# One layer of attention and SwiGLU on 8 cores: the last LayerNorm's first segment is scaled early and centred by TensorE, and four weight pieces ahead of the end are loaded one by one

## The diff under test

1. `loads_of` makes single loads from `SINGLES` = 4 pieces ahead of the e pieces on. These are d9.0 to d9.3, which went in two pairs.
2. Segment 0 is scaled as soon as its sum is final: DVE multiplies it by -1 and by the negated gain, behind the statistics of that segment, into `y_row`. ACT's L402 and POOL's L310 are gone.
3. The mean is taken off by PE: ACT scales the identity by the mean (`mean_ident`, 128x128), and a new `center_first` at the end of PE's program puts the scaled segment (times identity) and the negated gain (times `mean_ident`) into one sum in PSUM bank 2. DVE's last instruction on segment 0 reads that bank.
4. ACT makes `mean_ident` ahead of the standard deviation, not behind it.

```diff
 def loads_of(stream):
     loads, i = [], 0
+    near_end = len(stream) - sum(p.kind == "e" for p in stream) - SINGLES
     while i < len(stream):
-        count = 1 if stream[i].kind == "e" else 2
+        count = 1 if i >= near_end else 2
...
-            pool.wait_ge(gain_turned, 1)
-            pool.wait_ge(act_centered, 1)
-            nc.gpsimd.tensor_tensor(y_row[:, COLS[0]], y_row[:, COLS[0]], ln2[:, 0, COLS[0]], ALU.mult)\
-              .then_inc(pool_centered, 1)
...
+            act.wait_ge(meanvar_made, 2)
+            nc.scalar.activation(mean_ident[:, :], ident[:, :], ACT.Identity, scale=meanvar[:, 0:1])\
+              .then_inc(mean_ident_made, 1)
             deviation(1)
-            act.wait_ge(x1_tr, 2)
-            nc.scalar.activation(y_row[:, COLS[0]], ps[:, SEGMENTS[0].bank, 0:SEGMENTS[0].width], ACT.Identity,
-                                 bias=meanvar[:, 0:1], scale=-1.0).then_inc(act_centered, 1)
...
                     nc.vector.bn_stats(stats[:, m, :], ps[:, segment.bank, 0:segment.width]).then_inc(stat_made, 1)
+                    if which and m == 0:
+                        dve.wait_ge(gain_turned, 1)
+                        dve.wait_ge(x1_tr, 2)
+                        nc.vector.scalar_tensor_tensor(out=y_row[:, COLS[0]], in0=ps[:, segment.bank, 0:segment.width],
+                                                       scalar=-1.0, in1=ln2[:, 0, COLS[0]], op0=ALU.mult,
+                                                       op1=ALU.mult).then_inc(first_gained, 1)
...
                     if n == 0:
-                        dve.wait_ge(pool_centered, 1)
+                        dve.wait_ge(first_centered, 1)
+                        gained_row = ps[:, GAINED_BANK, 0:SEGMENTS[0].width]
...
+            def center_first():
+                gained_row = ps[:, GAINED_BANK, 0:SEGMENTS[0].width]
+                pe.wait_ge(first_gained, 1)
+                nc.tensor.matmul(gained_row, ident[:, :], y_row[:, COLS[0]], start=True, stop=False)
+                pe.wait_ge(mean_ident_made, 1)
+                nc.tensor.matmul(gained_row, mean_ident[:, :], ln2[:, 0, COLS[0]], start=False,
+                                 stop=True).then_inc(first_centered, 1)
```

More of the change, by code:

```diff
@@ L37 @@
 END_BLOCKS = (2, 1, 2)
+SINGLES = 4
 Load = namedtuple("Load", "first count")
@@ L116, in trunk_rows @@
     SPREADS = 4
+    GAINED_BANK = 2
     AT = [0]
@@ L147, in trunk_rows @@
         meanvar = sb("meanvar", [P, 2])
+        mean_ident = sb("mean_ident", [P, P])
         std = sb("std", [P, 1])
@@ L245, in trunk_rows @@
         centered = sem("centered")
-        act_centered = sem("act_centered")
-        pool_centered = sem("pool_centered")
+        first_gained = sem("first_gained")
+        mean_ident_made = sem("mean_ident_made")
+        first_centered = sem("first_centered")
         out_made = sem("out_made")
@@ L537, in layer_norm_2 @@
                     if n == 0:
-                        dve.wait_ge(pool_centered, 1)
+                        dve.wait_ge(first_centered, 1)
+                        gained_row = ps[:, GAINED_BANK, 0:SEGMENTS[0].width]
                     else:
                         dve.wait_ge(centered, n)
-                    nc.vector.scalar_tensor_tensor(out=y_row[:, COLS[n]], in0=y_row[:, COLS[n]],
-                                                   scalar=rstd[:, :], in1=ln2[:, 1, COLS[n]], op0=ALU.mult,
+                        gained_row = y_row[:, COLS[n]]
+                    nc.vector.scalar_tensor_tensor(out=y_row[:, COLS[n]], in0=gained_row, scalar=rstd[:, :],
+                                                   in1=ln2[:, 1, COLS[n]], op0=ALU.mult,
                                                    op1=ALU.add).then_inc(out_made, 1)
@@ L761, in _ @@
                     residual(x1_cols, SEGMENTS)
+            center_first()
 def kernel(**inputs):
```

## The computation

```python
y = swa_sink_attention(x, a_w_in[j], a_sinks[j], a_w_out[j])
x = layer_norm(DEEPNORM_ALPHA * x + y, ln_g[i, 0], ln_b[i, 0])
x = layer_norm(DEEPNORM_ALPHA * x + swiglu_ffn(x, ffn_w_gate_up[i], ffn_w_down[i]), ln_g[i, 1], ln_b[i, 1])

def layer_norm(x, g, b):
    xf = x.astype(jnp.float32)
    mu = xf.mean(-1, keepdims=True)
    var = jnp.square(xf - mu).mean(-1, keepdims=True)
    return ((xf - mu) * lax.rsqrt(var + LN_EPS) * g + b).astype(x.dtype)
```

## Where the time went without the edit

| what | value |
|---|---|
| time, median of 3 runs | 535.28 us (535.16 to 535.72) |
| profiled execution's own time | 534.84 us |
| its span, slowest core (1) | 532.7 us |
| spans of the 8 cores | 529.3 to 532.7 us |
| PE busy | 418.1 us (78%) |
| DVE, ACT, POOL busy | 36.0, 32.4, 24.8 us |
| moved by DMA | 178.66 MB, mean 335 GB/s |

### One profiled run, no edit

The page is one execution under the profiler, slowest core; times in us unless marked ns, Lnnn a source line. Parts: engine busy times, 40 slices in busy tenths (PEclk is TensorE's granted clock), DMA queues, the critical chain, the costliest instruction groups (busy, mean ns, idle before and its releaser), DMA issues.

```text
span 532.7 us, 4176 instructions; the slowest of 8 cores (529.3 to 532.7 us)
## 1 busy us (share of the span) xinstructions
PE 418.1 (78%) x1820; PEld 153.1 (29%) x1820; DVE 36.0 (7%) x114; ACT 32.4 (6%) x81; POOL 24.8 (5%) x43
## 2 busy tenths in 40 slices
PE   5899989976786796878978877757677767688694
PEld 1343435422221351322323222213122122132141
DVE  2000314104000000000000000000000000000004
ACT  0000233200010000000000000000000000000010
POOL 7810000000000000000000000000000000000000
PEclk9999999988898888777777779898998898987876
DMA  8999999999999999999999999999999999999992
GB/s 260 338 346 344 335 348 334 349 342 349 338 346 346 346 344 347 342 346 346 344 340 347 346 348 343 351 344 342 351 341 341 342 341 351 343 347 352 342 329 84
DMA packets 13705, 178.66 MB, mean 335 GB/s; under 512 B 1524, under 2 KB 1780, under 8 KB 3064
## 3 DMA queue, kind: packets, MB, share of 16 engines
q1 hardware_dynamic: 13536, 178.32, 96.9%
q10 hardware_dynamic: 152, 0.08, 0.1%
HBM read 177.87 MB, written 0.52 MB: 335 GB/s over the span
## 4 chain that ended last, share of the span: by engine, by line
DMA 95%; PE 3%; DVE 1%; issue 0%; SPq 0%; DVEq 0%
DMA raw<-in_w_rows 95%; PE ps L607 2%; PE ps L585 1%; PE ps L595 1%; DVE y_row L541 0%; DVE y_row L530 0%; DVEq L130 0%; SPq L264 0%; SPq L263 0%; DVE stats L475 0%; DVE meanvar L478 0%; DVE stats L471 0%; SPq L274 0%; DVE rstd L484 0%
## 5 line engine op out<-in xcount | busy, mean ns | idle before, releaser
L585 PE MATMUL ps<-raw,x1t 128*64 128x512 f32 x704 | 198.6, 716 | 64.0 <-DMA raw<-in_w_rows 63.6
L585 PEld LDWEIGHTS ps<-raw,x1t 128*64 128x64 f32 x704 | 57.3, 160 | 196.7 <-issue 117.4
L595 PE MATMUL ps<-raw,hm 128*64 128x384 f32 (+2 forms) x480 | 88.7, 521 | 26.1 <-DMA raw<-in_w_rows 26.0
L595 PEld LDWEIGHTS ps<-raw,hm 128*64 128x64 f32 x480 | 36.6, 154 | 85.0 <-issue 76.1
L595 PE MATMUL ps<-raw,o_cols 128*64 128x512 f32 x128 | 31.8, 626 | 4.0 <-DMA raw<-in_w_rows 4.0
L508 DVE TENSOR_TENSOR hm<-sg,ps 128x256 f32<-128x256 f32 x11 | 4.6, 421 | 375.0 <-ACT sg L377 375.0
L585 PE MATMUL ps<-raw,head 128*64 128x512 f32 x128 | 29.4, 598 | 0.0
L370 ACT ACTIVATE gu_rows<-ps 128x512 f32<-128x512 f32 x11 | 6.6, 597 | 323.9 <-PE ps L585 323.9
L310 POOL TENSOR_TENSOR y_row<-y_row,ln 128x384 f32<-128x384 f32 x1 | 1.0, 992 | 498.1 <-ACT y_row L402 498.1
L305 POOL TENSOR_SCALAR bias<-head 64x192 f32<-64x192 f32 x32 | 21.9, 684 | 4.8 <-DMA head<-in_head 2.3
L570 PE MATMUL ps<-raw 128*128 128x512 f32 x32 | 16.5, 663 | 5.0 <-DMA raw<-in_w_rows 5.0
(11 more groups left out here) (72 smaller groups left out, 110.1 us busy)
## 6 DMA issues: line engine op xcount, KB each, us to landing
raw<-in_w_rows SPq DMA_DIRECT2D x82, 2048.0 KB, 24.4
raw<-in_w_rows SPq DMA_DIRECT2D x4, 512.0 KB, 21.5
raw<-in_w_rows SPq DMA_DIRECT2D x2, 768.0 KB, 21.3
raw<-in_x_halo SPq DMA_DIRECT2D x1, 1024.0 KB, 7.7
head<-in_head SPq DMA_DIRECT2D x1, 632.0 KB, 4.2
raw<-in_w_rows SPq DMA_DIRECT2D x2, 256.0 KB, 22.0
out_rows<-y_row SPq DMA_DIRECT2D x1, 256.0 KB, 2.2
out_rows<-y_row SPq DMA_DIRECT2D x1, 192.0 KB, 2.3
```

The lines of the kernel that those rows point to most:

```text
L585: step = nc.tensor.matmul(ps[half(h), bank, :], lhs(piece.part, b), slot[:, columns(2 * b + h)], start=first, stop=last)
L595: step = nc.tensor.matmul(ps[half(h), bank, 0:width], lhs, slot[:, cols], start=first, stop=last)
```

## Timing with the edit

The edit hardly moved the run time (-0.25%).

The changed kernel takes 534.41 us (median of 10 runs, 533.46 to 535.22) against 535.48 for the kernel before in the same runs (10, 535.16 to 536.92). The ratio, of means, is 0.9975, 95% interval 0.9965 to 0.9986: faster by 0.25% (0.20% by the medians), forecast 0.20%.

A forecast was written before the change was run, and what follows sets the result against it. Weight transfer bounds 95% of the span, so only work behind the last loads can shrink. Single loads (0.39 to 0.55 us) plus LayerNorm (0.6) give about 1.05 us: 535.28 to 534.2 us, range 533.5 to 535.3.

The forecast's parts named there:

- POOL held DVE, 0.6 us: Last LayerNorm: POOL's multiply lengthens DVE's 512-column last step; without it 1336 ns becomes about 750, saving 0.6 us.
- The cover of the added work: Last LayerNorm: scaling (0.6 us), `mean_ident` (0.35) and two centring matmuls (0.85 each at clock 0.81) hide behind other work.
- Rival 2: Last LayerNorm: second centring matmul comes late, DVE waits for PE and the gain is eaten; 534.8 us, chance 0.06.
- The floor set by the last e1 load, 2.4 us: End of e pieces: PE can end no earlier than about 2.4 us behind the last e1 load's landing.
- The 0.39 to 0.55 us of single loads: Last d and e pieces: single d loads let PE end 0.39 us earlier on core 0, 0.55 on core 1.
- all of the slowest cores gain: Chain's end: the three slowest cores stand within 0.5 us, so a gain counts only where all have it.
- rival 3: Last weight pieces: single loads bring nothing, since PE waits for late e loads with pairs too; 534.7 us, chance 0.13.
- the flow of the smaller loads: Last weight loads: smaller transfers flow no more slowly, costed at nothing; at worst 0.4 us lost.
- the time beyond the span: Execution time beyond the slowest core's span: left unchanged when the forecast carried the span's gain over to the time.
- rival 1: Last e pieces: PE falls to half clock while waiting for single pieces; 536.0 us, or some 539 throughout; chance 0.06 together.
- rival 4: Last pieces: single loads bring more, waits for e loads absorbing a half-clock stretch, up to 1.8 us; 533.5, chance 0.18.
- rival 5: Load queue: two more loads under way fill it and delay the transfers themselves by 3.3 us; 537.5 us, chance 0.04.

The follow-up runs named there:

- the slowed PE: Extra matmul a quarter as wide behind each of the 12 last pieces, added to the changed kernel: with pairs 547.97 us (1.0020), with single loads 545.55 us (0.9976).

## Review

### Why the prediction was right, point by point

- **POOL held DVE, 0.6 us: shown.** 1336 to 750 ns in the trace; POOL put back without the rest brings 0.43 of it. Together with the next two points the last LayerNorm is shorter by 0.59 us: DVE's last step starts 2.90 us behind the start of centring in before and 2.31 after, on every core.
- **The cover of the added work: shown.** `mean_ident` took 0.40 us (0.35 estimated), the scaling 0.54 (0.6) in DVE's wait, and DVE never waited for PE. The size of one term was off: PE's second matmul took 1.08 us at clock 0.81 and not 0.85, and ended 1.54 us behind the start of centring and not 1.25; DVE took its result at 1.79 and not 1.87 (core 5). So 0.25 us were to spare there. Rival 2 failed: with the first matmul behind the mean PE had 0.72 us more to do there (528.24 to 528.96) and DVE waited 0.33, so some 0.4 us were to spare at clock 1.00.
- **The floor set by the last e1 load, 2.4 us: right at clock 0.81.** Its six cores in the profile after end 2.37 to 2.38 us behind the landing; with pairs two end there too (2.37 and 2.38) and four at 2.53 to 2.97.
- **The 0.39 to 0.55 us of single loads: right in the profile on cores 0 and 1, and not seen in the time.** Both cores end their e pieces 0.46 and 0.52 us earlier, with the e1 load landed at the same time within 0.1 us. The step that failed is that all of the slowest cores gain. At clock 1.00 there is no backlog (rival 3), two of the six cores at 0.81 had none with pairs either, and the single loads alone measured 1.0003. The second step that failed is the flow of the smaller loads, put at nothing: the last 8 MB took 0.45 us longer, and beside pairs the single loads cost 0.43 us on a chip at full clock. Where PE lags further behind, they are worth more: about 2.4 us with the slowed PE. How much of the 0.9975 they gave is open: the profile of that run shows 0.81 on six cores, but they were not timed alone at that clock.
- **What filled the sum instead: the time beyond the span.** I took it as fixed (2.14 us in before). It is 1.74 to 1.87 in all ten executions of the changed kernel, so 0.35 us less. 0.59 and 0.35 are 0.94 us, 0.9982 of 535.5, which is what the LayerNorm alone measured the first time; the second time it measured 0.9973, some 0.4 to 0.5 us more than the two terms, and no run says why. The forecast of 1.05 us came out right in its sum by luck: one of its two terms was too large and a third was missing.
- **Half clock among the e pieces (rival 1): not seen** on any core of the two profiles of the changed kernel, and over all profiles it goes the other way. A half-clock stretch that begins within 1.3 us of the end of a wait for a d piece stands on 13 of 32 cores of the four kernels with pairs, at waits of 1.9 to 2.9 us, and on 2 of 72 cores of the nine with four single loads, at waits of 1.82 and 2.09 us. One of the two is core 2 of the kernel with the single loads alone, at half clock from 510.06 to 513.47; it still ended 2.00 us behind the last e1 load, so the later waits took the stretch up, as rival 4 has it. For a single e load PE waited up to 1.20 us in the profiles of the changed kernel and the granted clock stayed. The Trainium skill's page "TensorE: Matmul & The Clock Gate", section "HAM oscillation — how this bites in real kernels", tells of a kernel whose clock falls at every wait for a weight transfer, with waits of some 3 to 5 us. The waits for d and e pieces here are shorter, and the clock fell at some of them and not at others.
- **Queue (rival 5):** issues held, no bytes delayed by that; two were held and not three. The 0.45 us of slower flow is no hold: with 12 single loads the issue was held 8 us, and the last e load landed no later behind d9.3.

The LayerNorm change with pairs is better than the whole change on the one chip where both were timed, whose two profiles stood at clock 1.00 (0.9973 against 0.9986, 0.43 us). Whether the single loads pay on a chip like that of the first run, where six of eight cores stood at 0.81, was not timed.

### What to carry to other kernels

An instruction that takes nearly twice as long as its neighbour by size is worth more than the wait behind it: look for POOL reading SBUF beside a DVE instruction with two SBUF operands, and move one of the operands to PSUM or the work to another engine. Splitting the last transfers pays only if the engine still has a backlog when the final transfers land, and whether it has depends on its granted clock in that execution; and the smaller loads can take longer to land, as they did here. A cause with several terms is to be timed term by term: here the sum came out right though the single loads' term did not, and a term that nobody had put in made up for it.

### What the runs showed that I had not expected

The time beyond the longest span is 2.07 to 2.24 us in every execution of a kernel in which POOL has an instruction near the end (before, single loads only, and all four with an instruction of POOL added, the memsets too), and 1.74 to 1.93 in every execution of the others. It does not hang on what POOL does, or on whether anyone waits for it, or on PE's late matmuls, which stand in kernels of both kinds. This third of a microsecond lies behind the last recorded instruction: the record of the granted clock runs on for 2.39 to 2.44 us behind it on all cores of the first kind of kernel, and for 2.02 to 2.13 us on all cores of the second. What happens in it no trace shows, and so its cause stays open.
